# Gathering the last eight experts' tokens in fp32r from two parts of x, and handing mixer memory to weight slots tile by tile

**Profiler page.** One profiled execution on the slowest core, in us unless ns is written; L12 is line 12 of the kernel. 1 busy time (PEld: TensorE's weight loads), 2 busy tenths in 40 slices (PEclk: granted clock), 3 DMA queues, 4 the chain that ended last, 5 costly groups with the idle time before them and its releaser, 6 DMA issues.

```text
span 824.2 us, 15946 instructions
## 1 busy us (share of the span) xinstructions
PE 796.8 (97%) x6909; PEld 511.4 (62%) x6909; DVE 280.6 (34%) x615; ACT 186.7 (23%) x405; POOL 30.7 (4%) x126
## 2 busy tenths in 40 slices
PE   9999999998999999999899999999989999999993
PEld 8888576547555555555488876755565555555551
DVE  1196545733111111111344964365431111111114
ACT  1133324423111211000313224233231121200002
POOL 7300000000000000000020000000000000000001
PEclk9999999999999999999999999979999999999998
DMA  8864210399999999999594532004999999999992
GB/s 279 259 219 143 96 74 2 153 387 421 413 420 421 419 421 420 421 421 420 221 338 153 204 104 104 2 1 189 423 419 420 420 419 422 420 420 421 419 420 89
DMA packets 55855, 243.94 MB, mean 296 GB/s; under 512 B 9780, under 2 KB 14368, under 8 KB 31200
## 3 DMA queue, kind: packets, MB, share of 16 engines
q1 hardware_dynamic: 55344, 241.97, 73.2%
q0 software_dynamic: 432, 0.85, 0.4%
HBM read 241.75 MB, written 1.05 MB: 295 GB/s over the span
## 4 chain that ended last, share of the span: by engine, by line
PE 93%; DVE 5%; ACT 1%; issue 1%; POOL 0%; DVEq 0%; ACTq 0%; POOLq 0%
PE bank L548 28%; PE bank L1151 15%; PE bank L648 13%; PE bank L1158 7%; PE bank L1497 7%; PE bank L447 4%; PE bank L665 3%; PE bank L629 2%; PE bank L1298 1%; PE bank L1482 1%; PE bank L1125 1%; DVE inv L1909 1%; PE bank L1310 1%; PE bank L1441 1%; DVE inv_t L1911 1%
## 5 line engine op out<-in xcount | busy, mean ns | idle before, releaser
L548 PE MATMUL bank<-ring_more,xg 128*64 128x256 f32 x1088 | 129.6, 382 | 0.0
L1151 PE MATMUL bank<-x_cm,ring 128*128 128x256 f32 x576 | 125.8, 379 | 1.4 <-ACT x_cm L2128 1.4
L1151 PEld LDWEIGHTS bank<-x_cm,ring 128*128 128x128 f32 x576 | 109.0, 190 | 17.0 <-ACT x_cm L2128 1.5
L548 PEld LDWEIGHTS bank<-ring_more,xg 128*64 128x64 f32 x1088 | 75.3, 137 | 41.7 <-issue 5.7
L548 PE MATMUL bank<-ring,xg 128*64 128x256 f32 x768 | 92.1, 382 | 0.0
L852 DVE TENSOR_TENSOR y_lo<-bank,y_hi 128x512 fp32r<-128x512 f32 x32 | 22.1, 691 | 170.3 <-ACT y_hi L782 163.5
L548 PEld LDWEIGHTS bank<-ring,xg 128*64 128x64 f32 x768 | 53.9, 137 | 30.5 <-issue 6.1
L1158 PE MATMUL bank<-ring,x_cm 128*128 128x512 f32 x128 | 59.6, 614 | 0.0
L648 PE MATMUL bank<-ring_more,he 128*64 128x512 f32 x256 | 58.0, 592 | 0.0
L1497 PE MATMUL bank<-ring,x_cm 128*128 128x512 f32 x128 | 56.1, 594 | 0.0
L648 PE MATMUL bank<-ring,he 128*64 128x512 f32 x240 | 54.8, 594 | 0.0
(11 more groups left out here) (395 smaller groups left out, 843.4 us busy)
## 6 DMA issues: line engine op xcount, KB each, us to landing
ring_more<-in_exp_w_up SPq DMA_DIRECT2D x36, 1024.0 KB, 14.5
ring_more<-in_exp_w_down SPq DMA_DIRECT2D x32, 1024.0 KB, 18.4
ring_more<-in_exp_w_gate SPq DMA_DIRECT2D x32, 1024.0 KB, 14.9
ring<-in_exp_w_down SPq DMA_DIRECT2D x30, 1024.0 KB, 17.9
ring<-in_exp_w_gate SPq DMA_DIRECT2D x24, 1024.0 KB, 16.7
ring<-in_exp_w_up SPq DMA_DIRECT2D x24, 1024.0 KB, 12.2
ring<-in_w_in SPq DMA_DIRECT2D x22, 1024.0 KB, 7.5
ring<-in_w_out SPq DMA_DIRECT2D x8, 1024.0 KB, 6.3
```

Of the source, the lines that this page charges most:

```text
L548: m = T.matmul(b[half(c), HF * i:HF * i + HF], x, w[:, k, HF * c:HF * c + HF], start=(first and i == 0), stop=last, skip_group_check=True)
L1151: m = T.matmul(out_, w[:, k, c:c + n], x_cm[:, k, :], start=(k == 0), stop=(k == KD - 1))
```

**Old kernel.**

| what | value |
|---|---|
| median of three runs | 825.11 us |
| the profiled execution | 825.94 us, its span 824.2 us |
| TensorE (PE) busy | 796.8 us, 97% |
| VectorE (DVE) busy | 280.6 us, 34% |
| ScalarE (ACT) busy | 186.7 us, 23% |
| HBM read | 241.75 MB, 295 GB/s over the span |
| share of the chain that ended last | PE 93%, DVE 5%, ACT 1% |
| the chain by line: expert gate and up (L548) | 28% |
| expert down (L648) | 13% |
| gather (L447) | 4% |

**Reference program.**

```python
for l in range(DEPTH):                                  # DEPTH = 2
    proj = x @ w_in[l]
    gla_cols, ssd_cols, rwkv_cols = jnp.split(proj, ...)
    o_gla, o_ssd, o_rwkv = gla_mixer(...), ssd_mixer(...), rwkv7_mixer(...)
    x = layer_norm(ALPHA * x + concat(o_gla, o_ssd, o_rwkv) @ w_out[l], ln1_g[l], ln1_b[l])
    x = layer_norm(ALPHA * x + grouped_moe(x, ...), ln2_g[l], ln2_b[l])

def grouped_moe(x, router_w, router_b, w_gate, w_up, w_down):
    ...                                                 # gate: two experts per token are not zero
    for e in range(N_EXPERTS):                          # 16; w_gate, w_up 1024 x 512, w_down 512 x 1024
        he = silu(h @ w_gate[e]) * (h @ w_up[e])
        out = out + gate[:, e:e + 1] * (he @ w_down[e])
```

**Patch.** The gather of set 2 (`gather_parts`) multiplies twice, once with the part of x rounded to fp32r (`x_hi`, one block of 128 channels at a time) and once with the rest (`x_lo`), both with `pick` in fp32r, and sums the products in PSUM. ScalarE makes `x_hi` for step k+1 after it has taken step k; VectorE makes `x_lo`. The mixers' tiles are laid out in the order in which they die, and the first load of each slot over them waits for the last reader of the tiles below it instead of for `t_cat`; the order in which slots are handed out changes with it. `x_lo` also takes memory, and the rows of the second LayerNorm move from a ring slot to `xg`.

```diff
-            cycle = (aged[:4] + [NSLOT + i for i in range(EARLY)] + [NSLOT + MORE] +
-                     [NSLOT + i for i in range(EARLY, MORE)] + [NSLOT + MORE + 1] + aged[4:])
+            more = [NSLOT + i for i in range(MORE)]
+            cycle = (aged[:2] + more[:EARLY] + [NSLOT + MORE] + more[EARLY:EARLY + 3] + aged[2:4] + more[EARLY + 3:] +
+                     [NSLOT + MORE + 1] + aged[4:])
...
-        x_tm = sb("x_rows", [P, TT, D])
+        with ExitStack() as whole:
+            x_tm = whole.enter_context(nc.sbuf_tensor("x_rows", [P, TT, D], F32))
+        x_lo = sb("x_lo", [P, TT, D], mybir.dt.float32r)
...
-        spare = sb("spare", [P, FF // 2])
+        x_hi = sb("x_hi", [P, TT, P], mybir.dt.float32r)
...
-        ln2_rows = ring_more[:, 0].rearrange("p k n -> p (k n)").rearrange("p (a d) -> p a d", a=2)
         xg = sb("xg", [P, 3, GG, KD, SL])
+        ln2_rows = xg[:, 0].rearrange("p u k s -> p (u k s)").rearrange("p (a d) -> p a d", a=2)
         logit_q = xg[:, 1, 0].rearrange("p k s -> p (k s)")[:, 0:TT * P].rearrange("p (j s) -> p j s", j=TT)
-        pick = sb("pick", [P, TT, GU * HS])
+        pick_r = sb("pick", [P, TT, GU * HS], F32R)
+        pick = pick_r[:].bitcast(F32)
...
+        def mixers_left(slot):
+
+            if slot == NSLOT + MORE:
+                return (("t_ygla", 1),)
+            i = slot - NSLOT - EARLY
+            gone = {0: (("t_ygla", 1),), 1: (("t_ygla", 1),), 2: (("t_sssd", 1),), 3: (("t_yssd", 2), ("v_heads", 1)),
+                    4: (("t_yssd", 2),), 5: (("v_heads", 2),), 6: (("v_heads", 2),), 7: (("v_heads", 2),),
+                    8: (("t_yssd", 3), ("v_heads", 2))}
+            return gone.get(i, (("t_cat", 4),))
...
+        def gather_parts(k, out_):
+
+            for x in (x_hi, x_lo):
+                for j in range(TT):
+                    lhs = x_hi[:, j, :] if x is x_hi else x_lo[:, j, channels(k)]
+                    m = T.matmul(out_[:, GU * HS * j:GU * HS * j + GU * HS], lhs, pick_r[:, j, :],
+                                 start=(x is x_hi and j == 0), stop=(x is x_lo), skip_group_check=True)
+            return m
...
-                m = V.tensor_tensor(pick[:, j, :].rearrange("p (e s) -> p e s", e=per),
+                m = V.tensor_tensor(pick_r[:, j, :].rearrange("p (e s) -> p e s", e=per),
...
-                    into = side_cols(b_hid[n % 2], k % 2) if after == 1 else b_hid[n % 2]
-                    mark(gather(after, k, into, units=units_in(after, rounds)), "t_gather")
+                    if after == 2:
+                        pe.wait_ge(*at("v_xlo", k + 1))
+                        mark(gather_parts(k, b_hid[n % 2]), "t_gather")
+                    else:
+                        mark(gather(after, k, side_cols(b_hid[n % 2], k % 2)), "t_gather")
...
-                        mark(gather(after, k, b_hid[n % 2], units=GU), "t_gather")
+                        pe.wait_ge(*at("v_xlo", k + 1))
+                        mark(gather_parts(k, b_hid[n % 2]), "t_gather")
...
+            def x_high(k):
+
+                act.wait_ge(*at("t_gather", 2 * KD + k))
+                mark(A.activation(x_hi[:], x_tm[:, :, channels(k)], ACT.Copy), "s_xhi")
...
                     x_take(after, k, side_cols(b_hid[n % 2], k % 2) if after == 1 else b_hid[n % 2][:])
+                    if rounds == 1 and after == 2:
+                        x_high(k + 1)
                 y_high(n)
                 for k in behind:
                     x_take(after, k, b_hid[n % 2][:] if rounds == 1 else side_cols(b_hid[(n + k) % 2], 0))
+                if rounds == 1 and GG - 1 <= n < GU - 1:
+                    x_high(2 * (n + 1 - GG))
...
+            def x_low(k):
+
+                dve.wait_ge(*at("s_xhi", k + 1))
+                mark(V.tensor_tensor(x_lo[:, :, channels(k)], x_tm[:, :, channels(k)], x_hi[:].bitcast(F32), ALU.subtract), "v_xlo")
...
+                in_parts = rounds == 1 and GG <= n < GU
+                if in_parts:
+                    x_low(2 * (n - GG))
                 if n < N - 1:
                     take_hidden(n)
                     turned_pick(n)
                     product(n)
+                if in_parts:
+                    x_low(2 * (n - GG) + 1)
...
-                last = max(n for n, q in enumerate(loads) if q[0] == l and slot_of[n] == NSLOT + EARLY)
-                sp.wait_ge(*done(*last_use(*loads[last][:3])))
+                sp.wait_ge(*done("t_wgu", l, 2 * GU))
...
-                    sp.wait_ge(*done("t_cat", l))
+                    for name, count in mixers_left(slot):
+                        sp.wait_ge(*done(name, l, count))
```

More of the change, by code:

```diff
@@ L241, in mx @@
             return mixers.enter_context(nc.sbuf_tensor(name, shape, F32))
-        heads = mx("heads", [P, TT, D])
-        vec_rows = mx("vec_rows", [P, P])
+        inv = mx("inv", [P, TT, NH, CH])
+        inv_t = mx("inv_t", [P, TT, NH, CH])
+        lvl0 = mx("lvl0", [P, TT, NH, CH])
+        gla_k = mx("gla_k", [P, 2, S])
+        gla_kt = mx("gla_kt", [P, TT, GW])
+        st_rw = mx("st_rw", [P, 2, NC, HD])
+        gla_q = mx("gla_q", [P, 2, S])
+        st_gla = mx("st_gla", [P, 2, NC, HD])
         lr_w = mx("lr_w", [P, RW])
@@ L247, in hybrid_trunk @@
         alpha_w = mx("alpha_w", [P, GW])
+        low = mx("low", [P, S])
+        tm_t = mx("tm_t", [P, 2, 2, HD])
+        vec_rows = mx("vec_rows", [P, P])
+        b_tm = mx("b_tm", [P, P])
+        b_cm = mx("b_cm", [P, 2, S])
+        gla_vg = mx("gla_vg", [P, TT, 2 * GW])
+        xdt_tm = mx("xdt_rows", [P, TT, SW])
+        seg_a = mx("seg_a", [P, 2, 4, P])
+        seg_b = mx("seg_b", [P, 2, 4, P])
+        tmq = mx("tmq", [P, TT, 3, RW])
+        g_tm = mx("g_rows", [P, TT, RW])
+        big = mx("big", [P, 16 * S])
+        xbc = mx("xbc", [P, XB, S])
         gn_vec = mx("gn_vec", [P, 2, RW])
[L249 to L252, removed]
+        heads = mx("heads", [P, TT, D])
+        ar_cm = mx("ar_cm", [P, 2, 2, S])
+        a_w1 = mx("a_w1", [P, TT, NH, 2, HD])
+        sc = [mx(f"sc{i}", [P, 2, S]) for i in range(4)]
         z_tm = mx("z_rows", [P, TT, SW])
-        xbc = mx("xbc", [P, XB, S])
-        low = mx("low", [P, S])
+        k_cm = mx("k_cm", [P, 2, S])
+        st_ssd = mx("st_ssd", [P, 4 * HD])
         dt = mx("dt", [P, TT, SH])
@@ L258, in hybrid_trunk @@
         dte = mx("dte", [P, 4, SH])
-        big = mx("big", [P, 16 * S])
+        anchor = mx("anchor", [P, 2, 3, NC])
+        anchor_g = mx("anchor_g", [P, 2, 3, NC])
+        bonus = mx("bonus", [P, TT, NH])
+        gn = mx("gn", [P, 2, TT, NH])
+        rms = mx("rms", [P, TT, NH])
         rwc = big[:, 0:8 * S].rearrange("p (b s) -> p b s", b=8)
@@ L263, in hybrid_trunk @@
         gsc_tm = big[:, 6 * S:8 * S].rearrange("p (r n) -> p r n", r=2)
[L264 to L276, removed]
-        lvls = [lvl0, seg_a[:, 0].rearrange("p h (a s) -> p a h s", a=2)]
[L278 to L287, removed]
+        lvls = [lvl0, seg_a[:, 0].rearrange("p h (a s) -> p a h s", a=2)]
         mixers.close()
         ring_more = sb("ring_more", [P, MORE - EARLY, 4, BCOL])
-        ln2_rows = ring_more[:, 0].rearrange("p k n -> p (k n)").rearrange("p (a d) -> p a d", a=2)
         xg = sb("xg", [P, 3, GG, KD, SL])
+        ln2_rows = xg[:, 0].rearrange("p u k s -> p (u k s)").rearrange("p (a d) -> p a d", a=2)
         logit_q = xg[:, 1, 0].rearrange("p k s -> p (k s)")[:, 0:TT * P].rearrange("p (j s) -> p j s", j=TT)
-        pick = sb("pick", [P, TT, GU * HS])
+        pick_r = sb("pick", [P, TT, GU * HS], F32R)
+        pick = pick_r[:].bitcast(F32)
         slot_full = [ctx.enter_context(nc.semaphore(f"slot_full{i}")) for i in range(NSLOT + MORE)]
@@ L314, in hybrid_trunk @@
                      v_pick=1 / GU, v_gcol=1 / GU, v_gu=1, v_he=1, v_pick_t=1, v_ylo=1,
-                     s_xg=2, s_silu=1, s_yhi=1)
+                     s_xg=2, s_silu=1, s_yhi=1, s_xhi=1 / 2, v_xlo=1 / 2)
         for name, per in dict(
@@ L321, in hybrid_trunk @@
                 t_pos=1, t_hid_more=NE * (ROUNDS - 1), t_y_more=NE * (ROUNDS - 1),
-                v_proj=8, v_gates=2, v_ssmax=1, v_decay=1, v_ratio=1, v_bonus=1, v_kcm=1, v_bcm=1, v_rcm=1,
+                v_proj=8, v_gates=2, v_ssmax=1, v_decay=1, v_ratio=1, v_bonus=1, v_scaled=3,
                 v_pair=4, v_inv0=2, v_lvl=10, v_inv=10, v_q=1, v_carry=1, v_srw=3, v_gz=1, v_gcum=1, v_gqk=1,
@@ L521, in skip, with skip_in_rounds @@
                 if self.rounds == 1:
+                    eng.sem_inc(SIG[name].sem, SIG[name].per)
+            def skip_in_rounds(self, eng, name):
+                if self.rounds > 1:
                     eng.sem_inc(SIG[name].sem, SIG[name].per)
@@ L804, in experts_s @@
                     x_take(after, k, b_hid[n % 2][:] if rounds == 1 else side_cols(b_hid[(n + k) % 2], 0))
+                if rounds == 1 and GG - 1 <= n < GU - 1:
+                    x_high(2 * (n + 1 - GG))
             if rounds == 1:
                 st.have(act, "s_xg", KD)
```

(16 more changed lines are left out.)

**Outcome.** Slower: a run takes 1.4% more time than it did.

The kernel with the change took 836.04 us (median of four runs, 833.36 to 841.67) against 826.15 us for the kernel before in the same job. The ratio on record, 1.014 with a 95% interval of 1.0101 to 1.0178, is not the quotient of these two medians, which is 1.012. By the record it is slower by 1.0 to 1.8%, and lies outside the range that was forecast.

A forecast was written before the change was run, and what follows sets the result against it. The prediction took TensorE to bound the kernel, with transfers almost as tight, and subtracted 6.6 us for quicker gather steps, nothing for early slots or added helper work: 825.1 - 6.6 = 818.5 us, range 814.0 to 824.5.

The forecast's parts named there:

- TensorE sets the time around the change, not transfers: Experts: TensorE work is an unbroken row, 11.9 us per expert without gather; early slots add no gain of their own.
- A new gather step takes 0.45 us instead of 0.86: Gather of the last eight experts: four full-width fp32r matmuls per step, 0.41 x 8 x 2 layers = 6.6 us saved.
- the scatter's rows: Scatter: eight fp32r matmuls of 512 columns, four row groups abreast, hold the chain for 0.67 us; basis for 0.45 us.
- The added ScalarE copy: Gather: this copy and the VectorE subtraction, some 0.6 us each, run a step ahead, where both engines have room.
- The strongest way to the other side: Gather: fp32r costs as much as the fp32 pair, TensorE waits 0.5 us in 16 steps: 833 us; slower by over 1%: 0.07.

The follow-up runs named there:

- the gather in parts alone: Changed kernel with slots handed out as in the kernel before, each over the mixers waiting for `t_cat`; new gather and memory layout stay: 837.52 us, ratio 1.018.
- the slots alone: Changed kernel with the last eight experts gathered in fp32 again; slot order, early hand-over and layout stay: 826.79 us, ratio 1.003.

**Why the prediction was wrong.**

The main cause of the slower kernel is the gather in fp32r parts, and the larger half of its cost is a wait that it put into VectorE's queue: a copy of 0.15 us stood there behind a subtraction, and TensorE stood still for 2.27 us in each layer until the copy was done. The rest is 3.0 us, because the new gather steps are no quicker than the old ones and the product behind each is 0.15 us longer. With the gather in parts alone the kernel took 837.5 us (ratio 1.018, 1.0113 to 1.0246), with the slots alone 826.8 us (1.003, 0.9997 to 1.0063), beside 824.8 us before. With the copy moved ahead of the subtraction in VectorE's order the changed kernel took 827.9 us (1.0058) instead of ratio 1.014.

Point by point:

- *TensorE sets the time around the change, not transfers.* Right. In no trace does TensorE wait for a transfer, and 415 GB/s in place of 56 in the stretch from 156 to 162 us brought no gain: with the early slots alone the ratio is 1.003 (0.9997 to 1.0063).
- *A new gather step takes 0.45 us instead of 0.86, 6.6 us saved in 16.* This is the step that failed; the term of the sum was wrong in size and sign. The step holds the chain for 0.90 us, and the fp32 product behind each step takes 0.15 us longer (3.58 for 3.43). Eight experts with two steps each are 0.37 us slower: 3.0 us lost. The estimate took the price from the scatter's rows, eight matmuls in 0.67 us, four row groups abreast. How 0.45 us comes from them is not worked out, and they give more: eight matmuls of 512 columns, four abreast, are 1,024 columns one after another in 0.67 us, and four matmuls of 256 columns that use all rows of the array are 1,024 columns too, which makes an estimate of 0.67 us a step and 3.0 us saved. The new matmuls came one after another, a load and a matmul every 0.165 us at best, and half of the new weights are read from elements 16 bytes apart, which puts 0.24 us on top.

  The rows that carried the price were in the kernel before: on the page weight loads of 64 columns take 137 ns on average from `xg` (experts), and the gather's take 193 ns (median, 240 to 430 us) from `x_rows`, whose elements lie 16 bytes apart, so 56 ns per 64 columns go with the spread; 128 columns from `x_cm` take 190 ns in the projections. That makes an estimate of 190 + 112 = 302 ns for `x_lo`; 320 was measured, beside 188 from the contiguous block of the rounded part. With both passes loaded from that block the step fell from 0.90 to 0.66 us, and the time went from 836.0 to 833.3 us, with intervals that overlap. What stays open is the 0.15 us behind each step: the products kept it with either form of the weights.

  The Trainium skill says under "Door 1: The DMA port swizzle" on its page "SBUF — State Buffer" that accesses run at full rate while they stay in a line of 16 bytes and pay for each new line; by that rule a load whose every fp32 element is in a line of its own is slower, and the 320 against 188 ns agree. The same passage names 4 fp32 as the stride that is still free; the stride here is 4 fp32 and the load is 132 ns longer, so the measurement decides. The Trainium skill's page "TensorE: Matmul & The Clock Gate", section "LDWEIGHTS (loading the stationary operand)", says that a load's time follows its columns and not its rows; the traces agree, with 181 ns for a 32-row block of 128 columns and 188 ns for 128 rows. Its figure there, columns / 1.2 in ns, would be an estimate of 107 ns, and the rows have 188, so the rows decide.
- *The added ScalarE copy (the rounding of a block) and VectorE subtraction, some 0.6 us each, run a step ahead of their gather, where both engines have room.* The durations were right (0.64 and 0.61 us), but they came at a price that the sum put at nothing. The room was there, VectorE stood idle for most of the stretch, but this was the wrong question. A busy share says nothing about the order in a queue. The second subtraction of the fifth expert waited for TensorE's gather step of that expert, ScalarE's take of it and the rounded block (685.67 to 686.99 us), and the copy of the gate columns, which needs none of these, stood behind it. TensorE needs this copy done before its down product, which writes to the PSUM bank that the copy reads. TensorE waited 2.27 us per layer, 4.5 us in all; span times granted clock fell by 4.2 us when the copy was moved.
- *The granted clock* was no part of the sum. In the three profiles with this wait (the changed kernel, the one with the gather in parts alone, the one with both passes loaded from the contiguous block) the granted clock fell to its lower level right behind it in three of six layers, and the product then took 6.50, 5.35 and 5.35 us instead of 3.65. In the three profiles without the wait (the kernel before, the slots alone, the copy moved ahead) it fell there in none of six. Three of six against none of six is few cases, so that the wait brings the fall on is likely and not proven. The mean clock agrees in direction: 0.9827 to 0.9840 for the kernels with the wait, 0.9854 to 0.9883 for those without; but the slots alone, without the wait, also lie 0.0029 under the kernel before.
- *The strongest way to the other side* named a time of 833 us: new steps as dear as the old ones, and a wait of 0.5 us for ScalarE and VectorE in each of 16 steps. Its first half came true (0.90 for 0.86 us). In the second half the two engines were right and the place was wrong: not the steps waited but one product per layer, four and a half times as long. That the total came near it (836.0) is luck.

The account: 3.0 us in steps and products and 4.5 us in two waits are 7.5 us, where span times clock shows 8.2 us (821.2 - 813.0). The measured loss is 9.9 us between the medians of its own job, 11.2 us against the 19 runs beside the experiments, and 11.6 us by the ratio of 1.014. The 1.7 to 3.4 us beyond 8.2 go with the lower mean clock (0.9835 against 0.9883, an estimate of 0.0048 x 835 = 4.0 us). About half of that is accounted for by the falls behind the wait: three in six layers, so one per execution, at 2.85, 1.70 and 1.70 us. In the profiled run the changed kernel also reached its first layer's experts 6 us late, mostly because the clock was at 0.5 from 138 to 146 us. The kernel with both passes loaded from the contiguous block had a fall there too; but the kernel before and the one with the slots alone had one from about 540 us on, the same place of the second layer, so it is not laid to the change. Why the clock falls there in some runs and layers stays open.

**What to carry to other kernels.**

Price a change of matmul type by its weight loads as well as by its columns: count loads per step, take the row of a load with the same number of columns and the same spacing of elements, and ask what ran abreast in the row that the price comes from. Before work is added to a helper engine's queue, list what stands behind it there and who waits for that; an instruction that needs nothing new belongs ahead of one that waits for the round trip. The wait of TensorE cost its length and, in half of the six cases seen here, about the same again (1.7 to 2.9 us behind 2.27) by the granted clock that fell behind it.

**What was not expected of the hardware.**

A stop of TensorE of 2.27 us, out of full work at full clock, was followed by a fall of the granted clock to its lower level in three cases of six, and the product behind it took 5.35 to 6.50 us instead of 3.65. A weight load of 128 x 128 fp32r elements took 320 ns from elements 16 bytes apart and 188 ns from contiguous ones. Behind a run of fp32r matmuls with full-width weights the next fp32 product took 0.15 us longer (3.58 for 3.43 us), and it did so whether the fp32r weights were contiguous or not. No run isolates what of this is the first weight load behind a full-width matmul and what is the change of type.
